# Sparse layer entered with one head's queries and scores; V rows in other slots; last eight V rows added by VectorE

## The edit

The query chunks are made in sets of 2, 2, 4, 4 and 4 instead of four sets of 4. The scores of a two-chunk set for both tiles share one PSUM bank and one ScalarE copy. The fourth part of the query weights is loaded into the slot of part 1 instead of that of part 0, and the first four V rows go into the slot of part 0. The first four V gathers are issued when the U gathers are 8 ahead instead of 20. In the last step VectorE adds rows 8 to 15, weighted, straight into `x_tok`; ScalarE makes no diagonals and TensorE no products for them.

```diff
+QUERY_SETS = ((0, 2), (2, 4), (4, 8), (8, 12), (12, 16))
+def tiles_of_set(g):
+    return range(TILES) if QUERY_SETS[g][1] - QUERY_SETS[g][0] == 4 else [TILES - 1]
...
-    pl.add_unit(*peer_q(3), slot=place(("peer_q", 0)))
+    pl.add_unit(*peer_q(3), slot=place(("peer_q", 1)))
...
-    V_SLOTS = tuple(place(("peer_q", u)) for u in range(1, 4))
-    V_FROM = [("pq", 4 * u + 3) for u in range(1, 4)]
+    V_UNITS = (0, 2, 3)
+    V_SLOTS = tuple(place(("peer_q", u)) for u in V_UNITS)
+    V_FROM = [("pq", 4 * u + 3) for u in V_UNITS]
...
+    BY_PE = [HALF if s == STEPS - 1 else TOPK for s in range(STEPS)]
...
-        AHEAD = 4
-        for k in range(TOPK + AHEAD):
-            gather_u(k // TOPK, k % TOPK)
-        for s in range(STEPS):
-            for k in range(TOPK):
-                n = (s + 1) * TOPK + k + AHEAD
-                if n < STEPS * TOPK:
-                    gather_u(n // TOPK, n % TOPK)
-                gather_v(s, k)
+        def u_rows_ahead(n):
+            lane = n % VV
+            if n < VV and lane < UNIT // D:
+                return UV
+            return TOPK if n < 2 * UNIT // D else TOPK + 4
+
+        gathered_u = 0
+        for n in range(STEPS * TOPK):
+            while gathered_u < min(n + 1 + u_rows_ahead(n), STEPS * TOPK):
+                gather_u(gathered_u // TOPK, gathered_u % TOPK)
+                gathered_u += 1
+            gather_v(n // TOPK, n % TOPK)
...
-        for g in range(4):
-            for c in range(4 * g, 4 * g + 4):
-                feature_major(("pq", c), unit(("peer_q", g), KD, 512), c % 4, actT, KD, "h2T" if c == 0 else None)
-            wait_freed(pe, ("pq", 4 * g + 3))
+        for g, (c0, c1) in enumerate(QUERY_SETS):
+            for c in range(c0, c1):
+                feature_major(("pq", c), unit(("peer_q", c // 4), KD, 512), c % 4, actT, KD, "h2T" if c == 0 else None)
+            wait_freed(pe, ("pq", c1 - 1))
...
-            for k in range(TOPK):
+            for k in range(BY_PE[s]):
                 pe.wait_ge(diag_done, s * TOPK + k + 1)
...
-            dve.wait_ge(v_used, USED0 + (STEPS - TILES + t + 1) * TOPK)
+            s = STEPS - TILES + t
+            if BY_PE[s] < TOPK:
+                dve.wait_ge(weights_done, HALVES * (s + 1))
+                for k in range(BY_PE[s], TOPK):
+                    n = s * TOPK + k
+                    dve.wait_ge(v_in[n % VV], 16 * (n // VV + 1))
+                    own(dve.scalar_tensor_tensor(x_tok[:, t, :], v_row(n), pick_w[:, t, k:k + 1], x_tok[:, t, :], ALU.mult, ALU.add))
+                dve.sem_inc(v_used, TOPK - BY_PE[s])
+            dve.wait_ge(v_used, USED0 + (s + 1) * TOPK)
```

More of the change, by code:

```diff
@@ L37 @@
 PICKS = PH * TOPK
+QUERY_SETS = ((0, 2), (2, 4), (4, 8), (8, 12), (12, 16))
+SET_OF_HEAD = [next(g for g, (c0, c1) in enumerate(QUERY_SETS) if c0 <= 2 * h < c1) for h in range(PH)]
+LAST_SET = len(QUERY_SETS) - 1
+def tiles_of_set(g):
+    return range(TILES) if QUERY_SETS[g][1] - QUERY_SETS[g][0] == 4 else [TILES - 1]
 SH, SKV, MH2, HD2 = 12, 3, 4, 64
@@ L202, in make_plan @@
     transposed("h2T")
-    for g in range(4):
-        for c in range(4 * g, 4 * g + 4):
+    for g, (c0, c1) in enumerate(QUERY_SETS):
+        for c in range(c0, c1):
             pr(("pq", c), "scalar")
-        for t in range(TILES):
+        for t in tiles_of_set(g):
             pr(("sc", t, g), "scalar")
-        if g == 0:
+        if c1 == 4:
             memory_keys(0)
@@ L298, in two_blocks @@
     memory_unit(0, ("km2", 0, 1))
-    pl.add_unit("sub_keys", [(0, 2 * PH, PK, a["sub_keys_T"])], ("sc", TILES - 1, 3))
+    pl.add_unit("sub_keys", [(0, 2 * PH, PK, a["sub_keys_T"])], ("sc", TILES - 1, LAST_SET))
     peer_q = lambda u: (("peer_q", u), [(0, KD, 512, cols_of(a["w_peer_q"][0], 512 * u, 512))], ("pq", 4 * u + 3))
@@ L631, in two_blocks @@
     HALF = TOPK // HALVES
+    BY_PE = [HALF if s == STEPS - 1 else TOPK for s in range(STEPS)]
     DOTS0, USED0 = UV, VV
-    u_bank0 = (pl.nth["sc", TILES - 1, 3] + HALVES * TILES) % BANKS
+    u_bank0 = (pl.nth["sc", TILES - 1, LAST_SET] + HALVES * TILES) % BANKS
     assert u_bank0 % HALVES == 0
     h2_banks = lambda t: psum[:, (u_bank0 + HALVES * t) % BANKS:(u_bank0 + HALVES * t) % BANKS + HALVES, :]
-    peer_bank = lambda t, half: (pl.nth["sc", TILES - 1, 3] + HALVES * t + half) % BANKS
+    peer_bank = lambda t, half: (pl.nth["sc", TILES - 1, LAST_SET] + HALVES * t + half) % BANKS
     E_BANK = {("pickT", 0): 6}
@@ L968, in scores @@
         def scores(g):
+            c0, c1 = QUERY_SETS[g]
+            if len(tiles_of_set(g)) == 1:
+                both = wait_product(act, ("sc", TILES - 1, g)).rearrange("p (t c k) -> p t c k", t=TILES, k=PK)
+                give(act.activation(sc[:, :, c0:c1, :], both, ACT.Copy), ("sc", TILES - 1, g))
+                return
             for t in range(TILES):
-                copy_out(("sc", t, g), sc[:, t, 4 * g:4 * g + 4, :])
+                copy_out(("sc", t, g), sc[:, t, c0:c1, :])
         def memory_keys(layer):
@@ L1000, in _ @@
         transposed("h2T")
-        for g in range(3):
-            queries(4 * g, 4 * g + 4)
+        for g in range(LAST_SET):
+            queries(*QUERY_SETS[g])
             scores(g)
-            if g == 0:
+            if QUERY_SETS[g][1] == 4:
                 act.wait_ge(zeros_ready, 1)
@@ L1014, in _ @@
         queries(14, 16)
-        scores(3)
-        act.wait_ge(freed["scalar"], pl.freed["sc", TILES - 1, 3][1])
+        scores(LAST_SET)
+        act.wait_ge(freed["scalar"], pl.freed["sc", TILES - 1, LAST_SET][1])
         for t in range(TILES):
@@ L1023, in _ @@
                 gelu(s, x)
-                diagonals(s, x)
+                if HALF * x < BY_PE[s]:
+                    diagonals(s, x)
             if s + 2 < STEPS:
@@ L1357, in _ @@
         keys = unit("sub_keys", 2 * PH, PK)
-        for g in range(4):
-            for c in range(4 * g, 4 * g + 4):
-                feature_major(("pq", c), unit(("peer_q", g), KD, 512), c % 4, actT, KD, "h2T" if c == 0 else None)
-            wait_freed(pe, ("pq", 4 * g + 3))
-            for t in range(TILES):
-                bank = begin(("sc", t, g))
-                for c in range(4):
-                    ins = pe.matmul(bank[:, c * PK:(c + 1) * PK], pq[:, 4 * g + c, t * P:(t + 1) * P], keys[:, 4 * g + c, :],
+        for g, (c0, c1) in enumerate(QUERY_SETS):
+            for c in range(c0, c1):
+                feature_major(("pq", c), unit(("peer_q", c // 4), KD, 512), c % 4, actT, KD, "h2T" if c == 0 else None)
+            wait_freed(pe, ("pq", c1 - 1))
+            whole = tiles_of_set(g)
+            for t in range(TILES):
+                if t == 0 or len(whole) > 1:
+                    bank = begin(("sc", max(t, whole[0]), g))
+                at = 0 if len(whole) > 1 else t * (c1 - c0)
+                for c in range(c0, c1):
+                    ins = pe.matmul(bank[:, (at + c - c0) * PK:(at + c - c0 + 1) * PK], pq[:, c, t * P:(t + 1) * P], keys[:, c, :],
                                     start=True, stop=True)
-                end(ins, ("sc", t, g))
-            if g == 0:
+                if t in whole:
+                    end(ins, ("sc", t, g))
+            if c1 == 4:
                 memory_keys(0)
-        wait_freed(pe, ("sc", TILES - 1, 3))
+        wait_freed(pe, ("sc", TILES - 1, LAST_SET))
         def weighted_sum(s):
             t = s % TILES
-            for k in range(TOPK):
+            for k in range(BY_PE[s]):
                 pe.wait_ge(diag_done, s * TOPK + k + 1)
@@ L1380, in weighted_sum @@
                     ins = pe.matmul(psum[:, peer_bank(t, half), :], diag[:, k, :], v_row(n)[:, 512 * half:512 * half + 512],
-                                    start=(s < TILES and k == 0), stop=(s >= STEPS - TILES and k == TOPK - 1), skip_group_check=True)
+                                    start=(s < TILES and k == 0), stop=(s >= STEPS - TILES and k == BY_PE[s] - 1), skip_group_check=True)
                 ins.then_inc(v_used, 1)
@@ L1850, in search @@
             if part == 0:
-                wait_freed(dve, ("sc", t, h // 2))
+                wait_freed(dve, ("sc", max(t, tiles_of_set(SET_OF_HEAD[h])[0]), SET_OF_HEAD[h]))
                 for x in range(2):
```

## What the kernel has to compute

```python
def peer_ffn(h, w_q, sub_keys, u_tab, v_tab):          # h: 256 tokens x 1024; 8 heads, 16 picks each
    q = (h @ w_q).reshape(b, s, 8, 2, 128)
    sc = jnp.einsum('bshpc,hpkc->bshpk', q, sub_keys)
    top_v, top_i = lax.top_k(sc, 16)
    ...                                                 # best 16 of 16 x 16 sums -> idx, gate = softmax
    u = u_tab[ix]                                       # rows of 1024 f32, picked by idx
    act = jax.nn.gelu(jnp.einsum('chkd,cd->chk', u, hx))
    vv = v_tab[ix]
    return jnp.einsum('chk,chkd->cd', (gx * act).astype(vv.dtype), vv)
...
x = x + peer_ffn(h2, w_peer_q[l], peer_sub_keys[l], peer_u[l], peer_v[l])
return rmsnorm(x, g_final)
```

## The kernel as it stood

| | before |
|---|---|
| time, median of 3 runs | 2394.37 us (2392.1 to 2395.88) |
| profiled execution, its own time | 2393.66 us |
| its span | 2391.8 us |
| busy in the span | PE 91%, DVE 65%, ACT 45%, POOL 21% |
| U gathers (L803), V gathers (L811) | 256 of 969 ns, 256 of 966 ns on POOL |
| DMA GB/s in slices 6, 7, 8, 9 of 40 (59.8 us each) | 49, 377, 396, 409 |
| V products (L1380) | 1024 matmuls, 497.0 us busy, 149.7 us idle before them, 145.6 of it released by the DMA of V rows |

### One profiled run, no edit

How to read it: one execution, slowest core, us unless ns; L and a number is a source line. 1 busy time by engine, 2 the same in 40 slices (tenths; PEclk the granted TensorE clock), 3 DMA queues, 4 the chain that set the end, 5 groups by cost and what they waited for, 6 DMA issues and landing times. The chain is left out here.

```text
span 2391.8 us, 27597 instructions
## 1 busy us (share of the span) xinstructions
PE 2170.9 (91%) x9548; PEld 1561.7 (65%) x9548; DVE 1551.4 (65%) x2535; ACT 1078.0 (45%) x1586; POOL 504.0 (21%) x530
## 2 busy tenths in 40 slices
PE   7999999777777777799899999999999999999996
PEld 5998867222222222257599887578888888888885
DVE  5774238666666665524555422579889898888987
ACT  3496013121222212114444324457777676776764
POOL 0000007777777777610000000000000000000000
PEclk9999999999999999999999999999999999999998
DMA  8444519999999999984253643269999999999993
GB/s 303 168 142 176 180 49 377 396 409 409 409 409 409 409 410 409 409 313 132 89 174 136 237 159 106 88 210 322 347 342 339 348 341 349 339 340 348 340 358 120
DMA packets 354921, 678.67 MB, mean 284 GB/s; under 512 B 13504, under 2 KB 221504, under 8 KB 354688
## 3 DMA queue, kind: packets, MB, share of 16 engines
q1 hardware_dynamic: 279008, 401.24, 49.7%
q0 software_dynamic: 75808, 276.07, 29.2%
HBM read 676.21 MB, written 1.05 MB: 283 GB/s over the span
## 5 line engine op out<-in xcount | busy, mean ns | idle before, releaser
L1380 PE MATMUL psum<-weight_ring,region 128*128 128x512 f32 x1024 | 497.0, 610 | 149.7 <-DMA weight_ring<-in_peer_v,region 145.6
L2101 DVE TENSOR_TENSOR weights_low<-weight_ring,piece_hi 128x2048 fp32r<-128x2048 f32 (+1 forms) x285 | 588.4, 2108 | 50.4 <-ACT piece_hi L1138 43.6
L1138 ACT ACTIVATE piece_hi<-weight_ring 128x2048 fp32r<-128x2048 f32 (+1 forms) x285 | 493.7, 1768 | 30.3 <-PE psum L1565 27.8
L1380 PEld LDWEIGHTS psum<-weight_ring,region 128*128 128x128 f32 x1024 | 174.5, 189 | 471.5 <-issue 310.2
L1937 DVE CUSTOM_DVE_ANT_0 weight_ring<-weight_ring,psum 128x1024 f32<-128x1024 f32 x224 | 273.5, 1221 | 212.8 <-DMA weight_ring<-in_peer_u,region 212.8
L1552 PE MATMUL psum<-piece_hi,tokens_hi 128*128 128x512 f32 x704 | 284.8, 405 | 4.9 <-DVE weights_low L2101 2.7
L803 POOL DMA_INDIRECT weight_ring<-in_peer_u,region x256 | 248.2, 969 | 148.8 <-DVE region L1912 59.9
L1554 PE MATMUL psum<-piece_hi,tokens_low 128*128 128x512 f32 x704 | 277.7, 394 | 0.0
L1553 PE MATMUL psum<-weights_low,tokens_hi 128*128 128x512 f32 x704 | 277.6, 394 | 0.0
L811 POOL DMA_INDIRECT weight_ring<-in_peer_v,region x256 | 247.2, 966 | 87.5 <-issue 63.1
L992 ACT ACTIVATE region<-constants,region 128x128 f32<-128x128 f32 x256 | 91.5, 395 | 292.3 <-PE psum L1380 217.2
(11 more groups left out here) (300 smaller groups left out, 3355.5 us busy)
## 6 DMA issues: line engine op xcount, KB each, us to landing
weight_ring<-in_w_exp_in SPq DMA_DIRECT2D x176, 1024.0 KB, 11.5
weight_ring<-in_w_exp_out SPq DMA_DIRECT2D x48, 1536.0 KB, 6.7
weight_ring<-in_w_in SPq DMA_DIRECT2D x12, 2048.0 KB, 7.8
weight_ring<-in_w_ffn_in SPq DMA_DIRECT2D x22, 1024.0 KB, 7.2
weight_ring<-in_w_exp_out SPq DMA_DIRECT2D x8, 2048.0 KB, 8.7
weight_ring<-in_w_out SPq DMA_DIRECT2D x6, 2048.0 KB, 8.9
weight_ring<-in_w_in_fox SPq DMA_DIRECT2D x5, 2048.0 KB, 7.8
weight_ring<-in_w_ffn_out SPq DMA_DIRECT2D x6, 1536.0 KB, 6.4
```

Of the source, the lines that this page charges most:

```text
L1138: act.activation(dst, src, ACT.Copy).then_inc(e_hi, 1)
L1380: ins = pe.matmul(psum[:, peer_bank(t, half), :], diag[:, k, :], v_row(n)[:, 512 * half:512 * half + 512], start=(s < TILES and k == 0), s ...
L2101: dve.tensor_tensor(low_of(n), piece(n), hi_of(n).bitcast(F32), ALU.subtract).then_inc(e_low, 1)
```

## Forecast, written ahead of the run

The prediction took the sparse layer as bound by its gathered rows' transfer. Entry 7.0 + first rows 2 + exit 2 - clock 1.5 = 9.5 us, 9 kept: 2385.4 us, 2379 to 2391 eight times in ten.

## Measured

The edit hardly moved the run time (-0.19%).

| | before | after |
|---|---|---|
| time, median of 12 runs each | 2393.95 us (2391.25 to 2395.88) | 2388.84 us (2385.99 to 2390.4) |
| ratio | | 0.9981, 95% interval 0.9973 to 0.9989 |
| profiled execution, its own time | 2393.66 us | 2390.01 us |
| its span | 2391.8 us | 2388.2 us |

The change takes 5.1 us off (4.5 by the ratio, 2.6 to 6.5 by its interval). First the page of the kernel after: the GB/s of the 40 slices, and the group of V products.

The account below looks back on a forecast made before the run.

Parts of the forecast that it names:

- the exit: At the sparse layer's end, VectorE's adds follow each landing and the last ends near 1048.5 us: 2 us gained.
- the transfers set the layer's length: In the sparse layer, transfer of 512 gathered rows is the bound, 409 GB/s from 500 to 1000 us; length hardly changes.
- The earlier start: At the layer's entry, two query chunks first instead of four move the search and first gather up by 7.0 us.
- the start's gain reaches the end, plus 2 us for a better filled start: From first gather to layer end, the entry's 7.0 us counted in full, plus 2 us for filling missing early transfers.
- Four V rows gathered early: In slices 7 and 8, four early V rows fill part of 6.6 us of missing transfers: 2 us gained.
- 1.5 us against it for TensorE's lower clock: Before the next layer, TensorE idles some 12 us longer and may restart at a lower clock: 1.5 us lost.
- The rival forecast of a slower kernel: Late fourth query weights at entry and TensorE's slow restart cost over 10 us: 2397 us; slower by over 0.2%, chance 0.05.

## Afterwards

### Why the prediction was right in its direction and too high in its gain

The prediction said 2385.4 us, 9 us less than before; measured is 2388.84, 5.1 us less. The main cause of the measured gain is the earlier first gather, 6.9 us, from 25.3 to 18.4 us behind TensorE's first query product, of which 4.1 us were lost in the stretch of gathers behind it (675.0 us instead of 670.9). By the traces the exit adds 1.6 us. Together they make 4.4 us, within the interval of 2.6 to 6.5 us. The times alone don't show the exit's part in the changed kernel: with the exit undone it took 0.9978 of the time before, with it 0.9981.

- **That the transfers set the layer's length** held. The kernel before, the kernel after and all six that were tried carry 409 GB/s from 100 to 600 us behind the first gather, and where bytes were missing at the start, the last gather came later.
- **The earlier start**: half of the four chunks' 14.05 us was to go, 7.0 us. From TensorE's first query product to the first gather it was 25.3 us and is 18.4 us: 6.9 us. This held.
- **That the start's gain reaches the end, plus 2 us for a better filled start.** This step failed. The stretch from first to last gather grew from 670.9 to 675.0 us instead of shrinking. The prediction counted on transfers that fill with the first gather as they did before, wherever it moves. They had filled there because two parts of the query weights, 4 MB, were requested at 354.62 us, 1.8 us ahead of the first gather. The third part waits for the product of the memory keys, and that didn't move; so the gathers ran alone for 5.8 us, the first 10 us carried 229 GB/s instead of 390 (3.9 us of transfers), and the 2 MB of the third part came in among the gathers. The 90 us behind those 10 carried 382 GB/s, against 380 before. With the memory keys multiplied after the first two chunks, so that this load was requested at 344.81 us, those 10 us carried 407 GB/s, the stretch was 669.2 us, and the kernel took 0.9959 of the time before, 9.8 us less.
- **Why not the wait.** TensorE stood 4.75 us for the third part, and its queries came 7 us late. That looks like the cause, but with these queries multiplied from weights that were there already (so that two heads got other rows, as many as before), and the load left in its place, the stretch fell only from 675.1 to 673.8 us. The wait also ends 27 us behind the first gather, and the bytes are missing in the first 10. So it is mostly the time at which the bytes go out that counts; the 1.3 us may be the wait or scatter.
- **Four V rows gathered early** were to bring the 2 us. With the V slots and the gather order of the kernel before, and the rest changed, the stretch was the same, 675.1 us. With the memory keys first they brought 1.4 us, about the scatter of one profile. The transfers missing in the kernel before, which they were to fill, are not missing at the start: the first 10 us carried 390 GB/s and the next 30 us 401 to 408, and only from 396 to 446 us it was 358. What was missing there is told below.
- **The exit**: 2 us were forecast, because the adds follow the landing of the last rows and not TensorE's pace. It is 1.6 us in every pair of traces: 29.5 to 29.6 us from the last V gather to the next product without it, 28.0 us with it in six kernels. A row costs VectorE 1.28 us, less than the 1.41 us that the half-row pairs suggested, but the last row took 19.9 us to land, where 19.6 were counted. The last three rows land at 1041.6, 1042.7 and 1044.0 us, as fast as VectorE adds them, so their adds run without a gap and end at 1045.5, 1.5 us behind the last landing.
- **1.5 us against it for TensorE's lower clock after 12 us more of idle time**: the idle time came (17.3 us against 3.7), the cost didn't come in the work right behind it. A product of 32 matmuls takes 7.07 us at full clock. The first one of the next layer took 8.81 us before and 8.80 us with the exit undone; with the exit changed it took between 7.36 and 8.93 us in six kernels. A cost further on is not ruled out, as the last paragraph of this section tells.
- **The rival forecast of a slower kernel** named the fourth part of the query weights as the one to come late. In the changed kernel it was the third, which the prediction had not looked at. TensorE didn't wait for the fourth there.

One more number is needed for reading the spans. The profiled executions differ by 3.6 us only, less than the medians. At the product at 1509.45 us the one after was still 6.9 us ahead (1516.33 before); at a matmul of the experts (the layer behind) it was 4.1 us ahead (1578.08 against 1582.22), behind a stretch in which TensorE's clock was low for longer: it was at 0.50 again from 1565 to 1568 us, which the kernel before doesn't show. From the one product to that matmul it was 65.9 us before and 68.6 after. Five of the six kernels with the exit changed have 68.6 to 68.9 us there, the sixth has 66.1, and the one with the exit undone 66.9. These are single executions. Whether the change brings this loss, which would be more than what its exit gains, no run here shows.

### What to carry to other kernels

A stage bound by transfers gains from an earlier start only what the transfers carry in the time won. When its first gather moves up, look at what else filled the transfers at that point, and move those loads up too: here one product placed elsewhere turned 4.5 us into 9.8. And where a stage ends on transfers, an idle engine that shares the last work gains the time from the last landing to the end, not the other engine's work.

### What the runs showed of the hardware

**Gathers alone start slowly.** In four kernels the first gathers had the transfers to themselves for 5.8 us. Five were issued in that time, 2.6 MB, and 193 to 195 GB/s were moved, 1.1 MB. With a load of 2 or 4 MB requested 1.8 to 2.7 us ahead of them, four kernels moved 381 to 405 GB/s in the same 5.8 us, with as many gathers issued.

**A gather's issue on GpSimd is not always as long.** In the kernel after, timeline of GpSimd and VectorE:

```profile
405.47 1.70 POOL L813 DMA_INDIRECT weight_ring<-in_peer_u,region  x1 [0.30 <-issue]
...
409.03 1.63 POOL L813 DMA_INDIRECT weight_ring<-in_peer_u,region  x1 [0.30 <-issue]
...
433.60 0.94 POOL L821 DMA_INDIRECT weight_ring<-in_peer_v,region  x1 [0.31 <-issue]
```

```profile
406.70 1.21 DVE L1960 CUSTOM_DVE_ANT_0 weight_ring<-weight_ring,work_tok 128x1024 f32<-128x1024 f32 x1
408.65 1.20 DVE L1960 CUSTOM_DVE_ANT_0 weight_ring<-weight_ring,work_tok 128x1024 f32<-128x1024 f32 x1
...
433.99 1.22 DVE L1960 CUSTOM_DVE_ANT_0 weight_ring<-weight_ring,psum 128x1024 f32<-128x1024 f32 x1 [1.19 <-DMA weight_ring<-in_peer_u,region]
```

Most issues take 0.94 us. In the first two steps many take 1.2 to 1.9 us, where VectorE's dot products run close behind one another and read both operands from SBUF, the on-chip memory for data. From 427 us on the second operand lies in PSUM, the memory of TensorE's sums, and the issues up to 1000 us have a median of 0.94 us again (at most 1.38). With 0.3 us between two issues and 1.28 us of transfer for a row at 409 GB/s, GpSimd is slower than the transfers while its issues are long: in the kernel with the memory keys multiplied after two chunks, and the V slots and gather order of the kernel before, it never waited for a semaphore of another engine for more than 0.3 us from 357 to 430 us, and yet the transfers stood at 303 to 354 GB/s from 395 to 430. The Trainium skill, on the page "SBUF — State Buffer", section "SBUF: two separate sides", says that the descriptors of GpSimd's DMAs (the lists of what to move) are written by GpSimd itself through a port that it shares with VectorE, and that some VectorE instructions lock it out. For the writing of descriptors it names VectorE's two-port modes; VectorE instructions with two SBUF inputs it names only against GpSimd instructions that read SBUF. The trace has 1.2 to 1.9 us against 0.94 beside dot products of the second kind. That is a coincidence in time; whether this port is the cause, no run here shows.

**TensorE's clock after an idle time.** The granted clock in windows of 1 us (columns of this view of one engine: busy us, clock, DMA share, GB/s), before and after:

```profile
1053.00:1054.00 1.00, 0.00 (x0) 0.76 1.05 410
...
1056.00:1057.00 1.00, 1.00 (x6) 0.50 1.05 385
...
1060.00:1061.00 1.00, 1.00 (x6) 0.82 1.06 399
```

```profile
1035.00:1036.00 1.00, 0.00 (x0) 0.77 1.01 391
...
1052.00:1053.00 1.00, 1.00 (x6) 0.70 1.03 368
1053.00:1054.00 1.00, 1.00 (x6) 1.00 1.11 352
```

In both the clock fell from 2.4 to 1.2 GHz (1.00 to 0.50) while TensorE stood idle: before between 1053 and 1054 us, with TensorE idle since 1051.0, and after between 1035 and 1036, idle since 1032.6. Before, it rose 5.7 us after work came back (1054.65 to 1060.4), and after, 2.8 us after it (1049.84 to 1052.6), although the idle time was 17.3 us instead of 3.7. The delay varies: with the same 17.3 us of idle time, the first product took 7.36 us in one kernel and 8.93 in another.
